# Weights streamed as pairs of chunks, 2 MB per transfer, through a ring of five places

**Profiler page.** The page is one execution under the profiler, slowest core; times in us unless marked ns, Lnnn a source line. Parts: engine busy times, 40 slices in busy tenths (PEclk is TensorE's granted clock), DMA queues, the critical chain, the costliest instruction groups (busy, mean ns, idle before and its releaser), DMA issues.

```text
span 970.4 us, 6139 instructions; the slowest of 8 cores (965.2 to 970.4 us)
## 1 busy us (share of the span) xinstructions
PE 611.2 (63%) x2476; PEld 251.9 (26%) x2476; DVE 368.3 (38%) x396; ACT 99.0 (10%) x175; POOL 76.4 (8%) x71
## 2 busy tenths in 40 slices
PE   0140197778987898778977978986657623323325
PEld 0140142223532343234333335432113300000000
DVE  3569854344444334334333111000021483333341
ACT  0110020001101000100101232110011100000000
POOL 0000000000000000000100000000000663333300
PEclk9965579899889989998988988586566655555555
DMA  8999999999999999999999999999999899999995
GB/s 276 340 340 341 343 338 344 343 345 341 337 347 341 340 341 342 339 339 348 344 335 339 345 340 334 337 343 341 333 336 345 281 343 343 347 323 342 346 337 186
DMA packets 45677, 323.79 MB, mean 334 GB/s; under 512 B 5840, under 2 KB 5968, under 8 KB 6480
## 3 DMA queue, kind: packets, MB, share of 16 engines
q1 hardware_dynamic: 35136, 253.51, 76.5%
q0 software_dynamic: 9216, 67.11, 20.3%
q10 hardware_dynamic: 1296, 2.77, 0.9%
HBM read 323.11 MB, written 0.26 MB: 333 GB/s over the span
## 4 chain that ended last, share of the span: by engine, by line
DMA 68%; PE 20%; DVE 8%; POOL 1%; issue 1%; SPq 1%; ACT 0%; POOLq 0%; DVEq 0%
PE ps L604 10%; DMA ring<-u_dram,eidx 9%; DMA ring<-w_i_dram 9%; DMA ring<-w_ada_dram 9%; DMA ring<-v_dram,eidx 8%; DMA ring<-w_out_dram 6%; DMA ring<-w_v_dram 6%; DMA ring<-w_maj_dram 5%; DMA ring<-w_gb_dram 5%; DMA ring<-w_k_dram 5%; DVE acc L926 4%; PE ps L618 3%; DMA ring<-w_query_dram 3%; DMA ring<-w_min_dram 3%; PE ps L642 1%; PE ps L634 1%
## 5 line engine op out<-in xcount | busy, mean ns | idle before, releaser
L604 PE MATMUL ps<-ring,hT 128*128 128x512 f32 x576 | 293.6, 667 | 70.9 <-DMA ring<-w_i_dram 17.8
L926 DVE SCALAR_TENSOR_TENSOR acc<-ring,cs,acc 128x2048 f32<-128x2048 f32 x90 | 211.6, 2351 | 224.3 <-DMA ring<-w_ada_dram 221.6
L604 PEld LDWEIGHTS ps<-ring,hT 128*128 128x128 f32 x576 | 119.4, 213 | 234.0 <-issue 148.4
L896 PE MATMUL ps<-ring,fa 128*32 128x512 f32 x224 | 53.2, 1044 | 109.8 <-DMA ring<-v_dram,eidx 92.6
L618 PE MATMUL ps<-ring,hT 128*32 128x512 f32 x448 | 62.9, 647 | 9.4 <-DMA ring<-w_gb_dram 9.4
L1252 DVE CUSTOM_DVE_ANT_0 ring<-ring,h2rep 128x2048 f32<-128x2048 f32 x21 | 48.0, 2291 | 54.5 <-DMA ring<-u_dram,eidx 54.3
L642 PE MATMUL ps<-ones,acc 128*128 128x1 f32 x160 | 25.8, 295 | 56.2 <-DVE acc L926 56.2
L896 PEld LDWEIGHTS ps<-ring,fa 128*32 128x32 f32 x224 | 5.8, 139 | 157.2 <-issue 98.5
L634 PEld LDWEIGHTS ps<-consts,ps_sb 128*128 128x128 f32 x224 | 36.1, 245 | 27.2 <-issue 27.1
L642 PEld LDWEIGHTS ps<-ones,acc 128*128 128x128 f32 x160 | 25.4, 253 | 59.2 <-DVE acc L926 56.7
L354 POOL TENSOR_SCALAR oml<-lb 128x2048 f32<-128x2048 f32 x1 | 4.0, 4017 | 465.8 <-ACT lb L482 465.8
(11 more groups left out here) (232 smaller groups left out, 326.5 us busy)
## 6 DMA issues: line engine op xcount, KB each, us to landing
ring<-w_ada_dram SPq DMA_DIRECT2D x96, 1024.0 KB, 26.5
ring<-w_ga_dram SPq DMA_DIRECT2D x16, 1024.0 KB, 24.2
ring<-w_gb_dram SPq DMA_DIRECT2D x16, 1024.0 KB, 26.2
ring<-w_out_dram SPq DMA_DIRECT2D x16, 1024.0 KB, 29.3
ring<-w_query_dram SPq DMA_DIRECT2D x16, 1024.0 KB, 29.6
ring<-w_k_dram SPq DMA_DIRECT2D x8, 1024.0 KB, 25.3
ring<-w_q_dram SPq DMA_DIRECT2D x8, 1024.0 KB, 21.8
ring<-w_v_dram SPq DMA_DIRECT2D x8, 1024.0 KB, 27.6
```

The costliest lines, as they stand in the source:

```text
L604: mm = pe.matmul(ps[t][:, :], hT[:, 4 * j + k, P * t:P * t + P], ring[:, c % RING, k, :], start=(j == 0 and k == 0), stop=(j == 3 and k == 3))
L896: mm = pe.matmul(ps[2][OWN * g:OWN * g + OWN, :], fa[:, (pair // GROUP) % 2, pair % GROUP, :], slots[slot_of[n % N_SLOTS]][:, W * g:W * g ...
L926: ins = dve.scalar_tensor_tensor(d, w, cs[:, k:k + 1], d, ALU.mult, ALU.add)
```

**Starting point.**

| | us |
|---|---|
| median of 3 runs | 972.57 (971.63 to 973.46) |
| profiled execution, its own time | 972.17 |
| its span, slowest core | 970.4 |
| spans of the eight cores | 965.2 to 970.4 |
| PE busy | 611.2 (63%) |
| DVE busy | 368.3 (38%) |
| ACT busy | 99.0 (10%) |
| POOL busy | 76.4 (8%) |
| moved by DMA | 323.79 MB, mean 334 GB/s |
| median from issue to landing of a transfer of `w_k`, `w_ada`, `w_gb` | 25.3, 26.5, 26.2 |
| chain of waits that ended last | DMA 68%, PE 20%, DVE 8% |

**Reference program.**

```python
ada = silu(c) @ w_ada + b_ada            # 2048 x 12288, one row: shift, scale, gate, twice
h = rmsnorm(x) * (1 + scale1) + shift1
parts = split(h @ w_in)                  # q, k, v | hq, f_fwd, f_bwd, i, g | gate_a, gate_b
A, B = diff_attention(q, k, v), hgrn2(hq, f_fwd, f_bwd, i, g)
y = sigmoid(gate_a) * (A @ w_branch_attn) + sigmoid(gate_b) * (B @ w_branch_hgrn)
x += gate1 * (y @ w_out)
h2 = rmsnorm(x) * (1 + scale2) + shift2
x += gate2 * peer(h2)                    # 8 heads x top 16 experts, rows of u and v gathered
out = rmsnorm(x)
```

**Modification.** One transfer now brings two neighbouring chunks of the same tensor: the host lays them side by side, so that each partition reads one run of 16 KB, and ten places of 1 MB become five of 2 MB with one semaphore each. A transfer is issued when both chunks that lie in its place were used. The chunks keep their size and their number; their order in the stream goes by pairs, and in a unit the two all-token chunks are now used one after the other, then the two own-token chunks.

```diff
--- before.py
+++ after.py
@@ -50,6 +50,7 @@
 SCALE1, SHIFT1, GATE1, SHIFT2, SCALE2, GATE2 = range(6)
 
 RING = 10
+PER = 2
 CHUNK = KT * W // 4
 PAIRS = 2 * TOPK
 GROUP = 4
@@ -248,24 +249,28 @@
                 eng.wait_ge(S("bank7_read"), bank7.index(what))
 
 
-        chunks, uses = [], {"pe_used": 0, "ada_used": 0}
+        chunks, loads, uses = [], [], {"pe_used": 0, "ada_used": 0}
 
         def stream(user, src):
-            uses[user] += 1
-            chunks.append((user, uses[user], src))
-            return len(chunks) - 1
+
+            loads.append(src)
+            for _ in range(PER):
+                uses[user] += 1
+                chunks.append((user, uses[user]))
+            return [len(chunks) - PER + n for n in range(PER)]
 
         ada_at, all_at, own_at = {}, [], {}
         next_ada = [0]
 
         def stream_ada(n):
-            for _ in range(n):
+            for _ in range(n // PER):
                 s, k = divmod(next_ada[0], KT)
-                ada_at[s, k] = stream("ada_used", a["w_ada"][s, k])
-                next_ada[0] += 1
+                for m, c in enumerate(stream("ada_used", a["w_ada"][s, k // PER])):
+                    ada_at[s, k + m] = c
+                next_ada[0] += PER
 
         def stream_own(i, name, n, parts=4):
-            own_at[i] = [stream("pe_used", a[name][n, j]) for j in range(parts)]
+            own_at[i] = [c for j in range(parts // PER) for c in stream("pe_used", a[name][n, j])]
 
         stream_ada(2 * KT)
         own_names = [("w_q", 0), ("w_q", 1), ("w_hq", 0), ("w_hq", 1), ("w_hg", 0), ("w_hg", 1)] \
@@ -275,11 +280,11 @@
         for u, (name, n, tiles) in enumerate(ALL):
             all_at.append([])
             own_at[u] = []
-            for j in range(4):
-                all_at[u].append(stream("pe_used", a[name][n, j]))
-                stream_ada(tiles - 1)
-                own_at[u].append(stream("pe_used", a[own_names[u][0]][own_names[u][1], j]))
-                stream_ada(tiles - 1)
+            for j in range(4 // PER):
+                all_at[u] += stream("pe_used", a[name][n, j])
+                stream_ada(PER * (tiles - 1))
+                own_at[u] += stream("pe_used", a[own_names[u][0]][own_names[u][1], j])
+                stream_ada(PER * (tiles - 1))
         for n in range(4):
             stream_own(GB + n, "w_gb", n)
         for n in range(4):
@@ -293,7 +298,7 @@
         assert next_ada[0] == 6 * KT
 
         def landed(eng, c):
-            eng.wait_ge(S(f"landed{c % RING}"), 16 * (c // RING + 1))
+            eng.wait_ge(S(f"landed{c % RING // PER}"), 16 * (c // RING + 1))
 
         def used_up(eng, c):
 
@@ -332,10 +337,12 @@
 
         @block.sync
         def _(sp):
-            for c, (user, count, src) in enumerate(chunks):
-                if c >= RING:
-                    used_up(sp, c - RING)
-                sp.dma_start(ring[:, c % RING, :, :], src).then_inc(S(f"landed{c % RING}"), 16)
+            for n, src in enumerate(loads):
+                c = PER * n
+                for m in range(PER):
+                    if c >= RING:
+                        used_up(sp, c + m - RING)
+                sp.dma_start(ring[:, c % RING:c % RING + PER, :, :], src).then_inc(S(f"landed{c % RING // PER}"), 16)
                 if c == own_at[WO + 1][0]:
 
                     sp.wait_ge(S("ob_ready"), 1)
@@ -776,11 +783,15 @@
             def unit(u, *between):
 
 
-                for j in range(4):
-                    all_tokens(u, j)
-                    own_chunk(u, j, hT)
+                for j in range(0, 4, PER):
+                    for m in range(PER):
+                        all_tokens(u, j + m)
                     if j < len(between):
                         between[j]()
+                    for m in range(PER):
+                        own_chunk(u, j + m, hT)
+                    for later in between[j + 1:j + PER]:
+                        later()
 
             def first_keys():
                 turned_keys(0, 3)
@@ -1301,7 +1312,7 @@
     cols = lambda v: v.reshape(-1, P).T
     wide = lambda v: np.broadcast_to(v, (P,) + v.shape)
 
-    slabs = lambda w: whole(w.reshape(w.shape[0] // W, 4, P, w.shape[1] // W, W).transpose(3, 0, 2, 1, 4))
+    slabs = lambda w: whole(w.reshape(w.shape[0] // W // PER, PER, 4, P, w.shape[1] // W, W).transpose(4, 0, 3, 1, 2, 5))
     quarters = lambda v: np.repeat(v.reshape(NG, W), OWN, axis=0)
     w_in = x["w_in"][0]
     H = HEADS * P
@@ -1318,7 +1329,7 @@
     b_ada = x["b_ada"][0].reshape(6, D)[by_use]
     lbt = {n: x[n].reshape(2, HEADS, P).transpose(2, 0, 1) for n in ("hgrn_lb_fwd", "hgrn_lb_bwd")}
     shared = {
-        "w_ada": whole(x["w_ada"][0].reshape(KT, P, 6, 4, W)[:, :, by_use].transpose(2, 0, 1, 3, 4)),
+        "w_ada": whole(x["w_ada"][0].reshape(KT // PER, PER, P, 6, 4, W)[:, :, :, by_use].transpose(3, 0, 2, 1, 4, 5)),
         "cT": cols(x["c"][0]),
         "b_ada": np.stack([cols(b_ada[s]) for s in range(5)], 1),
         "gains": np.stack([cols(x["norm1_g"][0]), cols(x["norm2_g"][0])], 1),
```

**After the run.** New time over old: 1.0167, so slower.

The kernel became slower: 988.54 us median (986.69 to 991.75, 4 runs) against 972.72 us (971.63 to 973.46, 4 runs), ratio 1.0167, interval 1.0152 to 1.0182. That is 16 us, over twice the 7 us that were forecast, and outside the range.

A forecast was written before the change was run, and what follows sets the result against it. Transfers were taken to bound the kernel nearly everywhere, at an unchanged rate. 972.6 + 6 (first projection) + 1.5 (turn to gathers) gave about 980 us, less a little for fewer completion writes: 979.5 us, range 969 to 985 us.

The forecast's parts named there:

- two such places: Start of the projections and turn from weights to gathers: only there the DMA runs out of issued work; 6 and 1.5 us added.
- the turn from weights to gathers: Where DMA share is already 0.76 and 0.53: router's start waits for a pair and its two products, 1 to 2 us more.
- one more conditioning chunk: Before the first projection: VectorE takes the first tensor's last two conditioning chunks together, adding 2.35 us to the path.
- The hole at the first projection: Place free only when both all-token chunks are used, about 145.8 us; DMA dry from 139.7 to about 147.5, losing 6 to 8 us.
- The way to the other side: Weight stream: 16 KB packets pay a fixed cost once, gaining some 9 us, ending about 970 us; chance of faster 0.23.

**Why the prediction was wrong.**

**Main cause.** The change cost 16 us, 1.67%, and the largest part of it is a late start. The small loads and x come through a second queue, which shares the 16 DMA engines with the weight queue by turns of one packet (one contiguous run, or one write that reports completion). With weights in runs of 16 KB instead of 8 KB a turn lasted twice as long: between the landings of two small loads, three loads apart, passed 20.5 us instead of 10.3 us. The load of x, behind eight of them, landed 66.1 us after its issue instead of 36.5 us. The norm's sums of x squared, which need x, started at 74.0 us instead of 44.8 us; behind them the column sums of the first conditioning tensor went from 67.2 to 86.2 us, and the first projection from 126.2 to 144.4 us. Meanwhile the ring was full and the transfers stopped: 7.5 us were lost between 60 and 140 us, and 12.7 us at the first projection, from 140 to 200 us.

Two kernels without the late x show it. With x issued ahead of the small loads, and TensorE's wait for these moved behind the column sums, the changed kernel took 980.1 us, ratio 1.0066; with runs of 8 KB and all the rest of the change it took 981.7 us, ratio 1.0078. In both the first loss was gone, and the second was 7.5 and 6.6 us. The late start is thus worth 0.89 to 1.01% by the differences of the ratios (1.0167 - 1.0078 and 1.0167 - 1.0066), 8.7 to 9.8 us, known to some 3 us by their intervals. The rest of the 16 us is the order by pairs, 2.2 us, and the release and landing by pairs, 4 to 5 us, below.

**"The change counts only where the DMA runs out of issued work, and there are two such places."** The two places meant were the start of the projections and the turn from weights to gathers. The rule was right, the count was wrong. This is the step that failed: the forecast took the first projection's start as 126.16 us plus the 2.35 us of one more conditioning chunk, so some 128.5 us. It put the effect of longer runs on the second queue at nothing, without a reason, and never asked what else shared the DMA engines in the first 60 us. The first projection started at 144.4 us. The third place was the wait for x: from 80 to 100 us the DMA share was 0.64. That the kernel became slower was forecast; 16 us instead of 7 was not.

**The hole at the first projection, 6 to 8 us.** The forecast was that a ring place comes free only when both chunks of a pair are used, so that the DMA runs out of issued work. Mechanism and size were right, for the kernel without the late x. With runs of 8 KB everywhere, the projection started at 128.53 us and the transfer into its place was issued at 146.03 us (forecast 128.5 and 145.8), and 6.6 us were lost from 140 to 200 us. The kernel before with only its order changed to pairs took 975.7 us against 973.5 us, ratio 1.0023; release and landing by pairs add 0.4 to 0.55% to it, 4 to 5 us. In the changed kernel the same hole was 6 us longer than with runs of 8 KB: the place was released 14.4 us later (160.44 instead of 146.03 us), and only 7.5 us of that had been spent already in the first hole.

**The turn from weights to gathers, 1 to 2 us more because the router's start waits for a pair.** It did not show: from 740 to 800 us 2.0 us were lost after the change and 2.2 us before.

**The way to the other side, a fixed cost of each packet saved, 9 us.** It did not exist at a size that can be seen. By the profile's queue table the weight queue moved 253.5 MB in 76.5% of the engines' time before and in 75.2% of a longer span after. For each engine that is 253510 KB / (0.765 x 970.4 us x 16) = 21.34 GB/s and 253500 KB / (0.752 x 989.9 us x 16) = 21.28 GB/s. Half as many packets, and the same rate; 1.3% more would have been 21.6.

**What stays open.** With runs of 8 KB, 6.4 us are lost between 200 and 740 us, in small dips without an empty queue, where the kernel before lost 1.8 us and the changed one none. With x issued first it is 2.2 us. These are single profiles; whether that stretch belongs to the layout or to the one execution was not settled. Nor do the two measures of the late start agree closely: by the losses between 60 and 200 us it would be 12.7 to 13.5 us, by the medians 8.7 to 9.8 us. So the shares of the parts are known to a few us only.

**What to carry to other kernels.**

Before making the transfers of one queue longer, list what else is loaded at the same time through another queue, and what waits for it: here a load of 1 KB waited 1.8 times as long because its neighbour's runs had doubled. Issue the load that heads the critical chain first, ahead of constants that are needed later. And where a ring of places feeds a saturated DMA, count at the tightest point how many transfers are still issued when the next place comes free; coarser places use up that reserve, while here runs of 16 KB gave nothing back over runs of 8 KB.

**What the runs showed of the hardware.**

A load of 1 KB took 20.7 us beside runs of 8 KB and 36.6 us beside runs of 16 KB; one of 1.5 KB took 28.5 and 54.5 us. The length of the transfer is not what counts: with transfers of 2 MB in runs of 8 KB the load of 1 KB took 20.7 us and x 37.7 us, as beside transfers of 1 MB (20.7 and 36.5 us). So a turn is not a whole transfer. With both queues at work the engines started as many packets of one as of the other (797 and 794, 839 and 834, and with 17 packets in a weight transfer against 9 in a small load 739 and 737), evenly spread: a turn is one packet, that is one run or one completion write. And the rate of a saturated queue did not move between runs of 8 and 16 KB (21.34 and 21.28 GB/s for each engine).
